# Expert weights as 2 MiB pair transfers in seven pair slots, features in another order

### Which function is being tuned?

```python
D_MODEL = 1024; N_EXPERTS = 32; TOP_K = 4; SWIGLU_LIMIT = 7.0; SWIGLU_ALPHA = 1.702

def moe_ffn(h, p):
    xt = h.reshape(-1, D)                                  # 256 tokens
    logits = (xt @ p['w_router'] + p['b_router']).astype(F32)
    top_val, top_idx = lax.top_k(logits, TOP_K)
    gates = jax.nn.softmax(top_val, axis=-1)
    ...                                                    # tokens gathered by expert
    def expert_block(args):
        e, x_b = args
        gu = x_b @ w_gu[e] + b_gu[e]                       # 1024 x 2048
        gate = jnp.minimum(gu[..., ::2], SWIGLU_LIMIT)
        up = jnp.clip(gu[..., 1::2], -SWIGLU_LIMIT, SWIGLU_LIMIT)
        return ((up + 1.0) * (gate * jax.nn.sigmoid(SWIGLU_ALPHA * gate))) @ w_dn[e] + b_dn[e]   # 1024 x 1024
    yb = lax.map(expert_block, (block_exp, xb))
    ...                                                    # weighted by the gates, added up by token
```

### Which lines change?

Two blocks with the same output columns (kq = 0 and kq = 1) become one transfer of 2 MiB. The row that a partition gets is the two neighbouring rows 2q and 2q+1 of one block, which lie next to each other in HBM: 16 KB in one piece. Partition 2q holds block kq = 0, partition 2q+1 block kq = 1. The input features therefore stand in another order on the partitions, and VectorE writes the tokens (HTF) and the activation (AC) in that order, with strided views. There are seven pair slots (14 MiB) in place of 15 slots; two of the seven have halves in different places and take two transfers of 1 MiB, and some pairs of the first and the last expert (APART) are also loaded as halves. TensorE waits once for a whole pair, before kq = 0, and SP waits until both halves of a pair are used. The loop over experts has laps of 7 instead of 10, with two experts behind it. The order of the loads before the first expert changes too. Weights in HBM, matmuls and their number stay.

```diff
-FIRST, GROUP = 2, 10
+FIRST, GROUP = 2, 7
...
-        SLOTS = ([(ring[:, (MOE_AT + j) % RING, :],) for j in range(RING)]
-                 + [(area(a, BLK)[0],) for a in (8192, 10240, 12288, 26260, 28308, 15932)]
-                 + [(con[:, con_slot:con_slot + BLK],), (vec[:, 0:BLK],), (vec[:, BLK:3 * BLK // 2], con[:, split:split + BLK // 2])])
+        def whole(a):
+            return a, (a[:, 0:BLK], a[:, BLK:2 * BLK])
+        def ring_pair(first):
+            return whole(ring[:, first:first + 2, :].rearrange("p r e -> p (r e)"))
+        PAIRS_AT = [whole(area(26260, 2 * BLK)[0]), ring_pair(0), ring_pair(2), ring_pair(4), whole(area(8192, 2 * BLK)[0]),
+                    (None, (area(15932, BLK)[0], area(12288, BLK)[0])), (None, (con[:, con_slot:con_slot + BLK], vec[:, 0:BLK]))]
+        APART = ((0, 1), (0, 3), (0, 4), (EXPERTS - 1, 4), (EXPERTS - 1, 5))
...
+        def in_halves(e, r):
+            return PAIRS_AT[(e * EXPERT_PAIRS + r) % PAIR_SLOTS][0] is None or (e, r) in APART
+        def pair_used(e, r):
+            return MOE_AT + e * EXPERT_BLOCKS + 4 * (r // 2) + 3 + r % 2
...
-            def expert_block(who, j, s):
-                at = 0
-                for part in SLOTS[s]:
-                    n = part.shape[1]
-                    sp.dma_start(part, weights[who * EXPERT_BLOCKS + (MOE0 + j), :, at:at + n]).then_inc(slot_of(s), 16)
-                    at += n
+            expert_rows = weights[MOE0:MOE0 + EXPERTS * EXPERT_BLOCKS].rearrange("(g b n) (q h) e -> g n q b (h e)", b=2, n=2, h=2)
+            expert_half = weights[MOE0:MOE0 + EXPERTS * EXPERT_BLOCKS].rearrange("(g b n) (q h) e -> g n h q b e", b=2, n=2, h=2)
+            def load_half(who, r, h, s):
+                sp.dma_start(PAIRS_AT[s][1][h], expert_half[who * 3 + r // 2, r % 2, h]).then_inc(half_loaded[2 * s + h], 16)
+            def load_pair(who, r, s):
+                if PAIRS_AT[s][0] is None:
+                    for h in range(2):
+                        load_half(who, r, h, s)
+                else:
+                    sp.dma_start(PAIRS_AT[s][0], expert_rows[who * 3 + r // 2, r % 2]).then_inc(half_loaded[2 * s], 16)
...
             with sp.Fori(0, LAPS) as K:
-                for i in range(GROUP):
-                    who = chosen(K * GROUP + (FIRST + i))
-                    for j in range(EXPERT_BLOCKS):
-                        g = (FIRST + i) * EXPERT_BLOCKS + j
-                        sp.wait_ge(block_used, K * (GROUP * EXPERT_BLOCKS) + (MOE_AT + g - SLOT_COUNT + 1))
-                        expert_block(who, j, g % SLOT_COUNT)
+                for i in range(FIRST, FIRST + GROUP):
+                    who = chosen(K * GROUP + i)
+                    for r in range(EXPERT_PAIRS):
+                        e, before = divmod(i * EXPERT_PAIRS + r - PAIR_SLOTS, EXPERT_PAIRS)
+                        sp.wait_ge(block_used, K * (GROUP * EXPERT_BLOCKS) + pair_used(e, before))
+                        load_pair(who, r, (i * EXPERT_PAIRS + r) % PAIR_SLOTS)
...
-                                slot, loads = loaded_by(E, i, block + 2 * kq + half, extra)
-                                if k == 0:
-                                    pe.wait_ge(slot_of(slot), loads)
+                                r, e = block // 2 + half, EXPERTS if extra else E + i
+                                slot = (e * EXPERT_PAIRS + r) % PAIR_SLOTS
+                                if k == 0 and (kq == 0 or in_halves(e, r)):
+                                    landed = LANDED[e, r, kq]
+                                    pe.wait_ge(half_loaded[2 * slot + kq], E * 16 + (landed - 16 * EXPERTS) if extra else landed)
...
-                        v.scalar_tensor_tensor(out=AC[:, c * n:(c + 1) * n], in0=TU[:, 0:n], scalar=1.0, in1=TG[:, 0:n], op0=ALU.add, op1=ALU.mult).then_inc(glu_done, 1)
+                        up, gate = (t[:, 0:n].rearrange("p (m h) -> p m h", h=2) for t in (TU, TG))
+                        v.scalar_tensor_tensor(out=AC[:, 0:2 * n].rearrange("p (h m b) -> p b m h", h=2, b=2)[:, c], in0=up, scalar=1.0, in1=gate, op0=ALU.add, op1=ALU.mult).then_inc(glu_done, 1)
```

More of the change, by code:

```diff
@@ L65 @@
 EXPERT_BLOCKS = 12
-SLOT_COUNT = 15
+EXPERT_PAIRS = EXPERT_BLOCKS // 2
+PAIR_SLOTS = 7
 ADA0 = LAYERS * LAYER_BLOCKS
@@ L423, in bass_two_blocks @@
         IOTA = {False: C("iota"), True: C("bucket")}
-        con_slot, split = CON["cos"][0], CON["level_b"][0]
-        assert CON["level_b"][0] - con_slot == BLK and NCON - split >= BLK // 2 and VEC["b_router"][0] + EXPERTS >= 3 * BLK // 2 <= VEC["w_router"][0]
-        SLOTS = ([(ring[:, (MOE_AT + j) % RING, :],) for j in range(RING)]
-                 + [(area(a, BLK)[0],) for a in (8192, 10240, 12288, 26260, 28308, 15932)]
-                 + [(con[:, con_slot:con_slot + BLK],), (vec[:, 0:BLK],), (vec[:, BLK:3 * BLK // 2], con[:, split:split + BLK // 2])])
-        assert len(SLOTS) == SLOT_COUNT and GROUP * EXPERT_BLOCKS % SLOT_COUNT == 0
+        con_slot = CON["cos"][0]
+        assert CON["level_b"][0] - con_slot == BLK and VEC["b_router"][0] >= BLK
+        def whole(a):
[5 more added lines that the diff above has]
+        APART = ((0, 1), (0, 3), (0, 4), (EXPERTS - 1, 4), (EXPERTS - 1, 5))
+        assert len(PAIRS_AT) == PAIR_SLOTS and GROUP * EXPERT_PAIRS % PAIR_SLOTS == 0 and MOE_AT % RING == RING - 1
         slot_loaded = [sem(f"slot_loaded{i}") for i in range(RING)]
-        far_loaded = [sem(f"far_loaded{i}") for i in range(SLOT_COUNT - RING)]
+        far_loaded = [sem(f"far_loaded{i}") for i in range(2 * PAIR_SLOTS - RING)]
+        half_loaded = far_loaded[0:2] + slot_loaded + far_loaded[2:]
         first_part = sem("first_part")
@@ L548, in ring_loads @@
             return sum(1 for b in range(slot, end, RING) if b not in HELD)
-        MOE_BEFORE = [ring_loads((MOE_AT + j) % RING, MOE_AT) for j in range(RING)]
         def states(B):
@@ L580, in outputs, with halves_landed @@
             return 4 * (B // 8) + max(0, B % 8 - 3)
[L582 to L592, removed]
+        def in_halves(e, r):
+            return PAIRS_AT[(e * EXPERT_PAIRS + r) % PAIR_SLOTS][0] is None or (e, r) in APART
+        def halves_landed():
+            count = [0, 0] + [16 * ring_loads(s, MOE_AT) for s in range(RING)] + [0] * (2 * PAIR_SLOTS - RING - 2)
+            landed = {}
+            for g in range((EXPERTS + 1) * EXPERT_PAIRS):
+                e, r = divmod(g, EXPERT_PAIRS)
+                for h in range(1 + in_halves(e, r)):
+                    count[2 * (g % PAIR_SLOTS) + h] += 16
+                    landed[e, r, h] = count[2 * (g % PAIR_SLOTS) + h]
+            return landed
+        LANDED = halves_landed()
+        def pair_used(e, r):
+            return MOE_AT + e * EXPERT_BLOCKS + 4 * (r // 2) + 3 + r % 2
         ADA_SIDE = (7, 6, 7, 6)
@@ L679, in _ @@
             sp.wait_ge(st_ready, 18)
-            expert_block(0, 6, 6)
-            expert_block(1, 0, 12)
+            load_half(0, 4, 0, 4)
+            load_half(1, 0, 0, 6)
             sp.wait_ge(rows_stored, 16)
             sp.dma_start(ROW3, bass.AP(row_scratch.tensor, 0, [[0, P], [1, 3 * D]])).then_inc(rows_loaded, 16)
-            ordered(OUT_AT + 2, MOE_AT + 2)
+            ordered(OUT_AT + 2, MOE_AT)
+            sp.wait_ge(block_used, MOE_AT - RING + 1)
+            load_half(0, 3, 1, 3)
@@ L685, in _ @@
+            sp.wait_ge(block_used, MOE_AT + 1 - RING + 1)
+            load_half(0, 1, 0, 1)
             sp.wait_ge(b3_ready, 1)
-            for j in range(9, 11):
-                expert_block(0, j, j)
-            expert_block(1, 1, 13)
+            load_pair(0, 0, 0)
+            load_half(1, 0, 1, 6)
             sp.wait_ge(mg_half, 2)
[L690 to L703, removed]
+            load_half(0, 5, 0, 5)
+            sp.wait_ge(block_used, MOE_AT + 2 - RING + 1)
@@ new lines, in _ @@
+            load_half(0, 1, 1, 1)
+            sp.wait_ge(block_used, MOE_AT + 4 - RING + 1)
+            load_pair(0, 2, 2)
+            sp.wait_ge(block_used, MOE_AT + 5 - RING + 1)
+            load_half(0, 3, 0, 3)
+            sp.wait_ge(f_tok, 3)
+            load_half(0, 4, 1, 4)
+            sp.wait_ge(f_tok, 4)
+            load_half(0, 5, 1, 5)
+            for r in range(1, EXPERT_PAIRS):
+                sp.wait_ge(block_used, pair_used(0, r - 1))
+                load_pair(1, r, (EXPERT_PAIRS + r) % PAIR_SLOTS)
@@ new lines, in _ @@
+            for i in range(FIRST + LAPS * GROUP, EXPERTS):
+                who = chosen(i)
+                for r in range(EXPERT_PAIRS):
+                    e, before = divmod(i * EXPERT_PAIRS + r - PAIR_SLOTS, EXPERT_PAIRS)
+                    if (i, r) not in APART:
+                        sp.wait_ge(block_used, pair_used(e, before))
+                        load_pair(who, r, (i * EXPERT_PAIRS + r) % PAIR_SLOTS)
+                for h in range(2):
+                    for r in range(EXPERT_PAIRS):
+                        if (i, r) in APART:
```

(27 more changed lines are left out.)

### What did one profiled run look like?

One profiled execution on the slowest core, in us unless ns is written; L12 is line 12 of the kernel. 1 busy time (PEld: TensorE's weight loads), 2 busy tenths in 40 slices (PEclk: granted clock), 3 DMA queues, 4 the chain that ended last, 5 costly groups with the idle time before them and its releaser, 6 DMA issues.

```text
span 2503.3 us, 37402 instructions
## 1 busy us (share of the span) xinstructions
PE 2443.1 (98%) x15201; PEld 1547.4 (62%) x15201; DVE 1203.6 (48%) x2517; ACT 531.4 (21%) x1135; POOL 76.5 (3%) x112
## 2 busy tenths in 40 slices
PE   8999999999999999999999999999999999999997
PEld 7866888668848888477878987333433343333332
DVE  5755666656656576544378745232223213221223
ACT  1101411011103311033444434111111111110111
POOL 0001000000000000000014400000000000000000
PEclk9999999999999999999999999999999999999999
DMA  7466254454444434454210147999999999999996
GB/s 287 167 185 255 72 202 168 178 209 168 168 170 188 163 146 167 176 201 168 101 51 4 55 150 286 405 420 420 420 420 420 420 419 416 420 420 413 413 420 287
DMA packets 92688, 639.60 MB, mean 256 GB/s; under 512 B 10760, under 2 KB 10792, under 8 KB 19072
## 3 DMA queue, kind: packets, MB, share of 16 engines
q1 hardware_dynamic: 90912, 631.78, 63.4%
q0 software_dynamic: 1600, 5.38, 1.0%
HBM read 634.48 MB, written 2.64 MB: 255 GB/s over the span
## 4 chain that ended last, share of the span: by engine, by line
PE 83%; SPq 6%; DMA 5%; DVE 3%; ACT 2%; issue 1%; DVEq 0%; POOL 0%
PE ps L1624 21%; PE ps L833 19%; PE ps L901 11%; PE ps L1090 6%; SPq L670 5%; PE ps L981 4%; DMA ring<-weights 3%; PE ps L824 2%; PE ps L1041 2%; PE ps L1328 1%; PE ps L1139 1%; PE ps L1337 1%; PE ps L1500 1%; DMA vec<-weights 1%; PE ps L950 1%
## 5 line engine op out<-in xcount | busy, mean ns | idle before, releaser
L1624 PE MATMUL ps<-ring,arena 128*64 128x512 f32 (+1 forms) x1248 | 344.6, 594 | 8.8 <-DMA ring<-weights 7.5
L1624 PE MATMUL ps<-arena 128*64 128x512 f32 (+1 forms) x1224 | 342.1, 594 | 5.0 <-DMA arena<-weights 4.0
L1624 PEld LDWEIGHTS ps<-ring,arena 128*64 128x64 f32 (+1 forms) x1248 | 114.9, 141 | 189.6 <-issue 163.2
L1624 PEld LDWEIGHTS ps<-arena 128*64 128x64 f32 (+1 forms) x1224 | 114.4, 142 | 178.3 <-issue 159.0
L833 PE MATMUL ps<-arena 128*128 128x256 f32 x960 | 220.8, 378 | 0.0
L833 PEld LDWEIGHTS ps<-arena 128*128 128x128 f32 x960 | 177.9, 189 | 24.2 <-issue 0.2
L3134 DVE TENSOR_SCALAR X<-ps 128x256 f32<-128x256 f32 (+1 forms) x64 | 28.8, 449 | 340.3 <-PE ps L1624 340.3
L1090 PE MATMUL ps<-arena,ring 128*128 128x256 f32 x784 | 173.5, 381 | 0.0
L901 PE MATMUL ps<-arena 128*128 128x512 f32 x352 | 165.5, 592 | 0.0
L1090 PEld LDWEIGHTS ps<-arena,ring 128*128 128x128 f32 x784 | 147.7, 190 | 24.9 <-issue 5.6
L833 PE MATMUL ps<-ring,X 128*128 128x256 f32 x640 | 151.4, 379 | 0.0
(11 more groups left out here) (575 smaller groups left out, 3509.1 us busy)
## 6 DMA issues: line engine op xcount, KB each, us to landing
ring<-weights SPq DMA_DIRECT2D x366, 1024.0 KB, 8.1
arena<-weights SPq DMA_DIRECT2D x153, 1024.0 KB, 23.6
con<-weights SPq DMA_DIRECT2D x25, 1024.0 KB, 23.1
vec<-weights SPq DMA_DIRECT2D x25, 1024.0 KB, 23.7
vec<-weights SPq DMA_DIRECT2D x25, 512.0 KB, 17.4
con<-weights SPq DMA_DIRECT2D x25, 512.0 KB, 21.8
vec<-vectors SPq DMA_DIRECT2D x1, 1671.5 KB, 20.7
con<-consts SPq DMA_DIRECT2D x1, 1568.0 KB, 25.3
```

Of the source, the lines that this page charges most:

```text
L1624: last = mm(put(half), stationary(4 * kq + k), part[:, at:at + 512], start=False, stop=(kq == 1 and k == 3))
```

### What were the times without the change?

| What | Value |
|---|---|
| Median of 3 runs | 2504.57 us |
| The profiled execution, its own time | 2505.14 us |
| Its span in the profile | 2503.3 us |
| Granted TensorE clock | 0.998 |
| TensorE matmul (PE) busy | 2443.1 us, 98% of the span |
| VectorE (DVE) busy | 1203.6 us, 48% |
| HBM read | 634.48 MB |
| Slices 27 to 36 of 40 (62.6 us each), GB/s moved | 405 420 420 420 ... 419 |
| Constants `vec` and `con` at the start | rows of 13 KB and 12 KB per partition |
| Loads of weights to arena slots | 1024 KB each, 23.6 us from issue to landing (median) |

### Did it help?

New time over old: 1.0077, so slower.

The changed kernel takes 2524.23 us (median of 4 runs, 2521.03 to 2525.95); the kernel before, measured beside it, takes 2504.21 us: ratio 1.0077, 95% interval 1.006 to 1.0094. It is slower by 19 to 20 us, and the predicted 2494 us lies on the other side.

A forecast was written before the change was run, and what follows sets the result against it. Expert-weight transfers were taken to bound the kernel, with TensorE almost as full. 2504.6 us, less TensorE's 13.7 us of weight waits, plus about 3 us for coarser hand-over, gave 2494 us, range 2484 to 2510 us.

The forecast's parts named there:

- the rate of long rows: Expert weight stream: 16 KB rows would move at 427 GB/s instead of 420, making the transfers 16 us shorter.
- the load queue is deep, so most of the coarser hand-over is hidden: Weight loads: with 26.8 us from issue to landing, waiting for and freeing whole pairs costs only about 3 us.
- the lost block of buffer: Weight slots: one block less of buffer costs 2.5 us of stream at 420 GB/s, counted within the 3 us.
- about even before the first expert: Kernel start: asking for 14 blocks ahead where there were 15 makes about no difference.
- the faster stream: Expert stretch: quicker weight transfers give back TensorE's 13.7 us of waiting for weights.
- The way to the other side: Weight stream: long rows stay at 420 GB/s, lost block and late releases add 2.5 and 5 us; 2512 us, slower 0.15.
- The cap by TensorE's waits: Expert stretch: gain cannot much exceed TensorE's 13.7 us of weight waits in 17 places; then its own work limits.
- the matmuls don't change: TensorE: the matmuls stay as they were, so no time was added for them.
- VectorE's strided step: Activation write: TensorE's wait for it, 6.0 us over 25 experts, may grow by a microsecond or two at most.

### Why was the prediction wrong?

**The main cause.** The change made a pair of blocks the unit in which TensorE waits for weights and in which SyncE (SP) reloads a slot, and that costs more than the longer rows give. With the changed kernel's slots and feature order, but rows of 8 KB, the kernel took 2511.8 us when every block was waited for and freed by itself, and 2533.0 us when pairs were: 21 us. Rows of 16 KB took about 9 us of that back (2524.2 us). The loss needs the three wide experts, which take up to 128 tokens instead of 64 and so 14 us of matmuls per group of four blocks instead of 7. The loads run dry there: the stream averages 383 to 386 GB/s around them against 426 elsewhere, 27 us of stream in all, where the kernel before lost 3 us. With the wide experts made narrow in both kernels, the changed one is no longer slower, but 3.7 us faster (2499.5 against 2503.2 us).

**Right: the rate of long rows.** The prediction put rows of 16 KB at 427 GB/s from a stretch at the start of the kernel, where rows of 12 and 13 KB run among shorter ones, against 420 for rows of 8 KB. Measured were 425 to 426 GB/s, and with the same waits and rows of 8 KB the kernel took 2533.0 us instead of 2524.2 us, a credit of 9 us. No expert row of 16 KB had been seen, so that the figure came this close is luck in part. The Trainium skill, in "DMA: Bandwidth & Descriptors", section "Bandwidth", gives 425 GB/s for a transfer of 16 MB, issued there from GpSimd, and a ceiling of 435 GB/s. The trace has the first rate in a queue of transfers of mostly 2 MiB, and no longer stretch of it reaches the second.

**Wrong: "the load queue is deep, so most of the coarser hand-over is hidden", 3 us.** This is the step that failed: the term measured 21 us. The depth, 26.8 us from issue to landing, was read from a stretch without a wide expert (1900 to 1980 us) and taken as reserve. Reserve is used up where the consumer is slow, and that was not looked for: wide expert 8 takes TensorE from 1773.8 to 1823.6 us, 49.8 us, in which the stream could deliver about 21 MB at 426 GB/s, ten pairs, while there are seven slots for pairs, and a slot comes free only when its pair is wholly used. The kernel before came through with dips only to 416 and 410 GB/s on average, so it had little to spare. The hand-over then costs twice. TensorE may begin a group only when whole pairs have landed, and so it begins, and frees, later: with that wait alone put back on top of halves the kernel went from 2518.2 to 2533.0 us, 14.8 us. And SP may reload only when the second half has been used: putting that back, and with it the reloading pair by pair, took the kernel from 2511.8 to 2518.2 us, 6.4 us, with intervals that overlap slightly. In the wide group the first half of a pair is finished 7 us before the pair counts as used, and the stream stands just then.

**Too high: the lost block of buffer.** The prediction counted 2.5 us for having 14 MiB instead of 15. The kernel before with 14 slots, each block still handed over by itself, took 2505.0 us against 2503.5 us, a ratio of 1.0003 with an interval across 1.

**Wrong: "about even before the first expert".** 14 blocks are asked for ahead where there were 15, as foreseen, but the stream then stands until the first slot is free again, and moves 153 GB/s instead of 285 from 1540 to 1560 us, 6 us. Even with halves handed over singly this was left (123 GB/s there, against 247 with 14 slots in the old order), and that kernel took 6.7 us more than the one with 14 slots. What of it is due to the feature order, what to the other first loads and what to the order of the reloads was not taken apart.

**The sum.** The prediction had -13.7 us for the faster stream and +3 us for the hand-over. In the runs it is about -9 us for the long rows, +21 us for the hand-over by pairs and +7 us for the feature order, the first loads and the order of reloads: +19 us. The way to the other side that the prediction named (long rows no faster, 7.5 us of lost buffer and late release, 2512 us) had the direction, but neither term.

**The cap by TensorE's waits, and "the matmuls don't change".** The prediction capped the gain at the 13.7 us that TensorE waited for weights. TensorE's waits in the changed kernel, from 1540 us to the end (total us, times, longest us):

```profile
PE ps L1658 <- DMA ring<-weights: 13.3, 11, 2.3
PE ps L1707 <- DVE arena L3179: 13.1, 26, 1.7
...
PE ps L1658 <- DMA arena<-weights: 3.3, 5, 0.8
```

Its waits for weights are 16.6 us, only 3 us more than before, although the span is 17.9 us longer. The rest stands elsewhere on TensorE. Its wait for VectorE's strided step grew from 7.5 to 13.1 us over 26 waits, where the prediction allowed a microsecond or two. And TensorE was busy for 2452.9 us instead of 2443.1 us with the same 15201 matmuls, at a mean granted clock of 0.994 instead of 0.998: their number did not change, their time did. About 3, 6 and 10 us make up the difference of the spans. How much of the two last would lie behind the loads anyway was not taken apart. Whether the cap holds was not tested: with the wide experts made narrow TensorE waits for weights for 54.4 us in the kernel before, and the gain there, 3.7 us, is far below that.

### What carries over to other kernels?

When loads and matmuls take almost equally long, the unit in which buffers are waited for and freed can matter more than their number (21 us here, against nothing measurable for one slot of 15). A larger transfer has to be paid for with the longest time that the consumer holds it, so look for the slowest consumer stage and ask whether the loads that are already allowed at its start last through it. Look at the DMA rate by stage, and not at its mean: three places that lost 8 to 9 us of stream each outweighed a rate that was better by 1.4% everywhere else. If long rows are wanted, an arrangement in which the halves can still be freed one by one, or a slow stage that is split or moved, might keep their gain; neither was run here.

### What did the runs show of the hardware?

VectorE took longer where it writes with a stride: the activation's last step took 424 ns before and 620 ns in the new feature order for the same 128x256 elements, and the tokens' first step 2.02 us for 128x1024, where the plain write took 1.22 us in the kernel with 14 slots and the old order. The first row is of the kernel before, the second of the changed one (count, then duration in ns, min/median/max):

```profile
L3139 DVE SCALAR_TENSOR_TENSOR arena<-X,arena x64: 424/424/692, 1558.7 to 2481.8; 128x256 f32<-128x256 f32 x58, 128x512 f32<-128x512 f32 x6
```
```profile
L3179 DVE SCALAR_TENSOR_TENSOR arena<-X,arena x64: 616/620/1099, 1560.0 to 2499.5; 128x256 f32<-128x256 f32 x58, 128x512 f32<-128x512 f32 x6
```

TensorE's granted clock fell for moments in the changed kernel, mostly right after it had waited for weights. After a wait of 2.3 us that ended at 1744.6 us it reads 0.50 from 1746 to 1748 us, the lower of its two levels (1.2 instead of 2.4 GHz). From 1680 to 1700 us it is 0.91 on average, with 17.7 of 20 us busy:

```profile
1680.00:1700.00 20.00, 17.71 (x79) 5.66 (x77) 4.87 (x10) 1.92 (x4) 0.00 (x0) 0.91 1.01 424
```

The kernel before kept 1.00 there. A lower mean clock alone does not make the kernel slower: without wide experts the mean over the whole execution is 0.991, the lowest of all, and the kernel is faster than the one before with 0.998. What the slow moments cost in the changed kernel was not measured apart.
